# Combining the two probability maps of differential attention on GpSimd, before the turn and the product with the values

## The chip, the cores and the metric

The kernel runs on one core of a Trainium2 chip. The core has five engines with queues of their own: TensorE (PE; PEld is its weight load), VectorE (DVE), ScalarE (ACT), GpSimd (POOL) and SyncE (SP, which issues most transfers). Each works through its own list of instructions in order and waits on semaphores that the others raise. The metric is the device time of one execution in microseconds. Three runs of the kernel before took 1129.92, 1133.12 and 1133.53 us; the median is 1133.12 us.

## The reference, cut to what matters

The program is a trunk of two layers over 128 context tokens and 256 latent tokens (384 rows, three tiles of 128). Layer 1 mixes by a convolution and latent attention, layer 2 by differential attention; each is followed by 32 experts with routing. The change is in layer 2's attention alone:

```python
def attend(q, k, v, scale):              # M independent maps per head, here two
    sc = einsum('bqhmd,bkhmd->bhmqk', q, k) * scale
    p = softmax(sc, axis=-1)
    return einsum('bhmqk,bkhd->bqhmd', p, v)

# diff_mixer
o = attend(q, k, v, DIFF_DK ** -0.5)     # 8 heads, 2 maps, 64 columns for a key, 128 for a value
lam = exp(sum(lambda_q1 * lambda_k1)) - exp(sum(lambda_q2 * lambda_k2)) + lambda_init
o = o[..., 0, :] - lam * o[..., 1, :]
o = rms_norm(o, subln_g) * (1 - lambda_init)
```

The two maps of a head share their values v. Context rows (tile 0) read 128 keys; latent rows (tiles 1 and 2) read 256 latent keys and 128 cached ones. All is float32.

## The kernel before, in words

Each engine has one program, written out by hand; there is no scheduler. PSUM has eight banks, and every piece of work that TensorE leaves in one has a name and a number in `psum_order()`. The number modulo 8 is the bank; before TensorE opens a piece (`opened`), it waits until the piece eight numbers earlier has been read by the engine named in the list ("s" ScalarE, "v" VectorE).

Layer 2's attention has 8 heads x 3 tiles x 2 maps = 48 units. `attention_steps(1)` takes two units in a step, and a head thus takes three steps, one for each tile: tile 0 is small (128 keys), tiles 1 and 2 are large (384 keys). In step s every engine does its part of several units:

- TensorE makes the scores of the two maps of tile s ("S"; the two products use different halves of the rows), turns the two probability maps of step s-1 with products against the identity ("pT", 1 or 3 for a map), and multiplies the turned maps of step s-2 by the values ("o", 1 or 3 for a map).
- VectorE takes the row maximum of both score pieces, copies one of three turned maps out of PSUM, and for each unit of step s-2 forms the reciprocal of the row sum and scales the output; the second map's is multiplied by -lambda and added to the first's.
- ScalarE takes the exponential with the row sum, into one of four buffers of `pbuf`, copies the other turned maps into `pTbuf`, and after each head squares the outputs tile by tile, with sums.
- GpSimd does nothing here. Its work before is the rotation of q and k, its work after is the multiplication by the norm (line 2150).

At the end of the stage ScalarE takes the roots of the 24 sums of squares (line 1448), VectorE multiplies the outputs (line 1654 and after), TensorE turns them and the output projection begins.

In the rows below, line 682 is any matrix product, 691 any turn, 1605 the row maximum, 1614 VectorE's copy of a turned map, 1618 the reciprocal, 1623 and 1630 the scaling of the first and second map's output, 1423 the exponential, 1432 ScalarE's copy of a turned map, 1232 the squares. Line 1499 is a helper for any elementwise product or sum on VectorE.

Of the kernel before, what the change touches and what calls it, by code (L numbers as in the profile page):

```python
# [24 lines left out]
P = 128  # L25
# [112 lines left out]


# [9 lines left out]
def attention_steps(l):  # L149

    n = len(attention_units(l))
    width, lag = ((1, 2), (2, 1))[l]
    for s in range(n // width + lag + 1):
        def units(behind):
            return [u for u in range(width * (s - behind), width * (s - behind) + width) if 0 <= u < n]
        yield (units(0), units(lag), units(lag + 1),
               ADA_AT_STEP.get(s) if l == 0 else None, ADA_AT_STEP.get(s - ADA_LAG) if l == 0 else None,
               [what for what, at in CONV_AT_STEP.items() if l == 0 and at == s])  # L160


def output_heads():


    steps = list(attention_steps(1))
    last_of = {(2 * NT * (h + 1) - 1): h for h in range(HEADS)}
    yield None
    for work in steps:
        yield next((last_of[u] for u in work[2] if u in last_of), None)  # L170

TURNED_READERS = ("sss", "ssv")


def psum_order():
# [9 lines left out]
    for l in range(DEPTH):  # L187
# [33 lines left out]
        for scores, turned, outs, sums, columns, conv in attention_steps(l):  # L221
            for u in scores:
                g.add(("S", l, u), "s")
            for u in turned:
                g.add(("pT", l, u), TURNED_READERS[l][u % 3])
# [73 lines left out]
def hybrid_trunk(nc, ins, tables, outs):  # L299
# [9 lines left out]
    with ExitStack() as ctx:  # L309
# [98 lines left out]
        o_o = a7[:, 0:NT * D].rearrange("p (t n) -> p t n", t=NT)  # L408

# [255 lines left out]
        def _(pe):  # L665
# [151 lines left out]
            def attention(l):  # L817
                units = attention_units(l)
                is_read(pe, ("qT", l, HEADS - 1))
                is_read(pe, ("kT", l, HEADS - 1))  # L820
                for scores, turned, outs, sums, columns, conv in attention_steps(l):
                    for u in scores:

                        h, t, m = units[u]
                        out = opened(("S", l, u))
                        part = slice(0, QK) if l == 0 else slice(DK * m, DK * m + DK)
                        keys = slice(0, P) if t == 0 else slice(P, 4 * P)
                        n = keys.stop - keys.start
                        product(out[:, 0:n], [(qT[part, h, tile(t)], kT[part, h, keys])], True)
                    for u in turned:  # L830
                        n = 1 if units[u][1] == 0 else 3
                        out = opened(("pT", l, u))
                        is_read(pe, ("S", l, u))
                        turn(out, [pbuf[:, u % 4, tile(j)] for j in range(n)])
                    for u in outs:
                        h, t, m = units[u]
                        tiles = [0] if t == 0 else [1, 2, 3]
                        out = opened(("o", l, u))
                        is_read(pe, ("pT", l, u))
                        v = v_e if l == 0 else v_o  # L840
                        w = NOPE if l == 0 else DV
                        product(out[:, 0:w], [(pTbuf[:, u % 4, j, :], v[:, s, w * h:w * h + w]) for j, s in enumerate(tiles)], True)
# [13 lines left out]

            def mixer_out(l):
# [10 lines left out]
                if l == 0:  # L868
                    is_read(pe, ("o", l, NT * HEADS - 1))
# [278 lines left out]
            for l in range(DEPTH):  # L1148
# [6 lines left out]
                attention(l)  # L1155
# [7 lines left out]
        def _(act):  # L1163
# [62 lines left out]
            def output_squares(h):  # L1226

                if h is not None:
                    is_read(act, ("o", 1, 2 * NT * (h + 1) - 1))
# [985 lines left out]
```

## Time and profile before

| | |
|---|---|
| median of three runs | 1133.12 us (1129.92 to 1133.53) |
| span of the profiled execution | 1126.3 us |
| median less span | 6.8 us |
| first scores of layer 2's attention | at 718.93 us |
| first scores of its last tile | at 771.76 us |
| root of the sums of squares | at 780.66 us |
| PE busy over the span | 971.2 us (86%) |
| DVE, ACT, POOL busy | 493.9, 334.2, 137.1 us |

The profile is of one execution, whose span runs from its first to its last instruction; the time that the runs list is longer by what lies around the span. A line of the timeline has the start, the duration of the merged instructions, the engine, the source line, what was written from what, and in brackets how long the engine had been idle and who released it. Ends of matmuls are modelled, so a gap between two starts says more than a duration. Where a VectorE instruction starts before the one ahead of it has ended, the distance of the starts is what it costs the queue.

### The profile page before, as it was taken

The numbers are of one execution on the slowest core, as the hardware profiler recorded it, in microseconds if no ns is written. First come the engines' busy times: TensorE is split into PE (matmuls) and PEld (weight loads), VectorE is DVE, ScalarE is ACT, GpSimd is POOL, SyncE is SP. The second block draws the span as 40 slices with busy tenths as digits, with TensorE's granted clock in tenths as the row PEclk, the third lists the DMA queues.
The fourth block names the chain that finished last, engine by engine and source line by source line (L and its number), as shares of the span: only waits on it lengthen the run. The fifth ranks groups of instructions, "written<-read, shape, count | busy, mean of one in ns | idle before, by whom it ended". The sixth has DMA issues, their size and how long they took to land.

```text
span 1126.3 us, 20777 instructions
## 1 busy us (share of the span) xinstructions
PE 971.2 (86%) x7714; PEld 643.1 (57%) x7714; DVE 493.9 (44%) x1295; ACT 334.2 (30%) x883; POOL 137.1 (12%) x193
## 2 busy tenths in 40 slices
PE   5899889999589888878869999998976898788877
PEld 3456645565445555555548888776544555554554
DVE  2079876531653333333340224587136443233335
ACT  3221353540513222222240101466023322222222
POOL 1400150000311010000010053200022010010000
PEclk8999999999689999989989999998987999999999
DMA  9999745783198999999882333200224999999994
GB/s 351 294 307 352 272 131 195 262 291 112 38 362 359 417 416 416 419 418 418 356 262 79 109 112 120 67 2 2 75 75 182 376 417 417 418 416 418 418 418 159
DMA packets 84912, 302.08 MB, mean 268 GB/s; under 512 B 5540, under 2 KB 34448, under 8 KB 68464
## 3 DMA queue, kind: packets, MB, share of 16 engines
q1 hardware_dynamic: 81584, 291.03, 66.8%
q0 software_dynamic: 2832, 8.61, 2.6%
q10 hardware_dynamic: 432, 1.57, 0.3%
q8 instruction: 42, 0.69, 0.2%
q14 instruction: 22, 0.18, 0.0%
HBM read 291.87 MB, written 9.32 MB: 267 GB/s over the span
## 4 chain that ended last, share of the span: by engine, by line
PE 49%; DMA 28%; DVE 14%; issue 3%; ACT 3%; POOL 1%; SPq 1%; DVEq 0%; ACTq 0%; POOLq 0%
PE banks L682 27%; DMA ring<-in_moe_w_up_dram 27%; PE banks L994 5%; DVE a L1564 5%; PE banks L691 4%; PE banks L1038 3%; PE banks L720 2%; DVE a L1499 2%; PE banks L989 2%; PE banks L1017 1%; DVE rt L1499 1%; PE banks L1057 1%; PE banks L1022 1%; DMA bc<-in_moe_be_dram 1%; DVE xT L1595 1%
## 5 line engine op out<-in xcount | busy, mean ns | idle before, releaser
L682 PE MATMUL banks<-ring,h_and_rows 128*128 128x256 f32 (+1 forms) x720 | 155.3, 379 | 2.3 <-ACT h_and_rows L1210 1.6
L682 PEld LDWEIGHTS banks<-ring,h_and_rows 128*128 128x128 f32 x720 | 136.0, 193 | 22.2 <-DMA ring<-in_ev_w_in_dram 2.4
L1262 ACT ACTIVATE a<-banks 32x256 f32<-32x256 f32 (+1 forms) x208 | 88.2, 424 | 197.3 <-PE banks L1017 98.7
L1595 DVE SCALAR_TENSOR_TENSOR xT<-banks,mod,xT 128x128 f32<-128x128 f32 x352 | 118.5, 409 | 55.8 <-PE banks L1038 55.8
L1038 PE MATMUL banks<-a 128*128 128x384 f32 x352 | 126.9, 504 | 3.7 <-ACT a L1262 3.3
L682 PE MATMUL banks<-h_and_rows,ring 128*128 128x384 f32 x384 | 127.9, 493 | 1.6 <-ACT h_and_rows L1210 1.6
L1499 DVE TENSOR_TENSOR a<-a,banks 64x128 f32<-64x128 f32 (+1 forms) x64 | 21.7, 340 | 237.4 <-ACT a L1245 237.4
L994 PE MATMUL banks<-ring,a 128*32 128x128 f32 x2560 | 91.2, 302 | 39.6 <-DMA ring<-in_moe_w_up_dram 37.6
L994 PEld LDWEIGHTS banks<-ring,a 128*32 128x32 f32 x2560 | 80.3, 122 | 64.4 <-issue 61.3
L682 PEld LDWEIGHTS banks<-h_and_rows,ring 128*128 128x128 f32 x384 | 73.0, 192 | 53.6 <-issue 3.5
L2172 POOL COPY a<-a 128x256 f32 (+1 forms) x60 | 38.7, 645 | 422.1 <-PE banks L994 206.3
L1038 PEld LDWEIGHTS banks<-a 128*128 128x128 f32 x352 | 64.1, 193 | 44.5 <-ACT a L1262 4.2
L989 PE MATMUL banks<-h_and_rows,a 128*64 128x256 f32 x640 | 73.5, 381 | 16.9 <-DMA h_and_rows<-in_moe_w_up_dram 16.8
L989 PEld LDWEIGHTS banks<-h_and_rows,a 128*64 128x64 f32 x640 | 51.1, 137 | 40.3 <-issue 26.5
L1564 DVE SCALAR_TENSOR_TENSOR a<-a,cols 128x399 f32<-128x399 f32 x120 | 66.3, 626 | 0.0
L1245 ACT ACTIVATE a<-banks 64x128 f32<-64x128 f32 (+1 forms) x64 | 19.9, 310 | 155.6 <-PE banks L994 75.7
L1022 PE MATMUL banks<-ring,a 128*32 128x256 f32 x640 | 42.8, 384 | 11.7 <-issue 8.2
L1423 ACT ACTIVATE pbuf<-banks,negmax 128x384 f32<-128x384 f32 (+1 forms) x72 | 36.2, 507 | 43.9 <-DVE negmax L1605 43.3
L682 PE MATMUL banks<-a,pTbuf 128*128 128x128 f32 (+1 forms) x336 | 44.7, 274 | 4.6 <-ACT pTbuf L1432 4.4
L691 PE MATMUL banks<-ident,a 128*128 128x128 f32 (+1 forms) x142 | 25.4, 349 | 24.6 <-DVE a L1499 10.1
L1585 DVE SCALAR_TENSOR_TENSOR xT<-banks,mod,xT 128x128 f32<-128x128 f32 (+1 forms) x32 | 11.9, 413 | 77.6 <-PE banks L682 77.6
L682 PEld LDWEIGHTS banks<-a,pTbuf 128*128 128x128 f32 x336 | 41.2, 191 | 8.0 <-ACT pTbuf L1432 7.5
(292 smaller groups left out, 1131.1 us busy)
## 6 DMA issues: line engine op xcount, KB each, us to landing
ring<-in_ada_w_dram SPq DMA_DIRECT2D x44, 1024.0 KB, 8.6
ring<-in_moe_w_gate_dram SPq DMA_DIRECT2D x44, 1024.0 KB, 16.6
ring<-in_moe_w_up_dram SPq DMA_DIRECT2D x44, 1024.0 KB, 18.6
ring<-in_moe_w_down_dram SPq DMA_DIRECT2D x44, 1024.0 KB, 17.9
h_and_rows<-in_moe_w_gate_dram SPq DMA_DIRECT2D x20, 1024.0 KB, 15.9
h_and_rows<-in_moe_w_up_dram SPq DMA_DIRECT2D x20, 1024.0 KB, 18.0
h_and_rows<-in_moe_w_down_dram SPq DMA_DIRECT2D x20, 1024.0 KB, 16.2
ring<-in_od_w_qkv_dram SPq DMA_DIRECT2D x12, 1024.0 KB, 5.4
```

The source lines that it names most:

```text
L682: mm = pe.matmul(out, lhsT, rhs, start=(k == 0), stop=(k == len(pairs) - 1))
L691: mm = pe.transpose(out[0:w, column:column + r], part, ident[0:r, 0:r])
L989: mm = pe.matmul(work[1][ROWS * k:ROWS * k + ROWS, 0:FF], rows[:, c, :], w[k][:, c, :], start=(c == 0), stop=(c == KD - 1), tile_position= ...
L994: mm = pe.matmul(work[1][q:q + HALF, 0:P], rows[:, c, 0:HALF], w[k][:, c, P * h:P * h + P], start=(c == 0), stop=(c == KD - 1), tile_posit ...
L1022: mm = pe.matmul(work[3][HALF * b:HALF * b + HALF, 0:256], hidT[:, n % BUFFERS, 0, HALF * j:HALF * j + HALF], w[:, D * j + 256 * b:D * j + ...
L1038: mm = pe.matmul(work[4 + 2 * (r % 2) + i][:, 0:TOK], y_pair[q % BUFFERS][:, P * (2 * r + i):P * (2 * r + i + 1)], weights_at[q % BUFFERS] ...
L1262: ins = act.activation(y_pair[q % BUFFERS][row:row + rows, width * b:width * b + width], work[3][rows * b:rows * b + rows, 0:width], ACT.Copy)
L1423: done(act.activation(pbuf[:, u % 4, 0:n], psum(("S", l, u))[:, 0:n], ACT.Exp, bias=negmax[:, u:u + 1], accum_out=rowsum[:, u:u + 1]))
L1499: return ve.tensor_tensor(out=out, in0=a, in1=b, op=op)
L1564: ins = ve.scalar_tensor_tensor(out=conv_acc[:, j, :], in0=src, scalar=w, in1=conv_acc[:, j, :], op0=ALU.mult, op1=ALU.add)
L1595: ins = ve.scalar_tensor_tensor(out=xT[:, c, a:b], in0=work_banks(l)[pair + k][:, a:b], scalar=mcol(l, 5, c, j), in1=xT[:, c, a:b], op0=AL ...
L2172: pool.tensor_copy(teT[n % BUFFERS][:, :, 0:rows], sortedT[:, :, bass.ds(first, rows)]).then_inc(sem("rowsT_ready"), 1)
```

## The change

For each tile the two exponential maps now go side by side into `maps`, a view of buffer a1 that is free by then (the program names it h_and_rows). VectorE forms the reciprocal of both row sums at once and the ratio -lambda x (sum 1)/(sum 2). GpSimd multiplies the second map by the ratio and adds it to the first. The combined map is turned once, multiplied by the values once, and the output is scaled by the reciprocal of the first sum. A new generator, `diff_steps`, gives each engine its order: in step s the scores of tile s, the reciprocal and ratio of tile s-1, the turn of tile s-2 and the product with the values of tile s-3. Of the turned maps VectorE copies that of tile 2, ScalarE the others. The squares of a head's outputs are one ScalarE instruction, and their sums are one VectorE reduction, which stands behind the scaling of tile 1 of the next head. Layer 1's functions keep their work and lose their branches for layer 2.

```diff
+MAPS = 2
+PAIRS_OF_MAPS = HEADS * NT
+TURN_LAG, OUT_LAG = 2, 3
+DIFF_TURNED_BY = "ssv"
+def diff_steps():
+    for s in range(PAIRS_OF_MAPS + OUT_LAG):
+        def pair(behind):
+            return s - behind if 0 <= s - behind < PAIRS_OF_MAPS else None
+        yield pair(0), pair(1), pair(TURN_LAG), pair(OUT_LAG)
...
+        maps = a1[:, :].rearrange("p (b m k) -> p b m k", b=4, m=MAPS)
...
+            def diff_attention():                                    # TensorE
+                for scores, combined, turned, out_of in diff_steps():
+                    if scores is not None:
+                        for m in range(MAPS):
+                            part = slice(DK * m, DK * m + DK)
+                            product(opened(("S", 1, MAPS * scores + m))[:, 0:keys.stop - keys.start],
+                                    [(qT[part, h, tile(t)], kT[part, h, keys])], True)
+                    if turned is not None:
+                        out = opened(("pT", 1, turned))
+                        pe.wait_ge(sem("maps_combined"), turned + 1)
+                        turn(out, [maps[:, turned % 4, 0, tile(j)] for j in range(1 if turned % NT == 0 else 3)])
+                    if out_of is not None:
+                        out = opened(("o", 1, out_of))
+                        is_read(pe, ("pT", 1, out_of))
+                        product(out[:, 0:DV], [(pTbuf[:, out_of % 4, j, :], v_o[:, s, DV * h:DV * h + DV])
+                                               for j, s in enumerate([0] if t == 0 else [1, 2, 3])], True)
...
             def output_squares(h):                                   # ScalarE
-                    for t in range(NT):
-                        k = NT * h + t
-                        mark(act.activation(scratch[:, P * k:P * k + P], o_o[:, t, DV * h:DV * h + DV], ACT.Square, scale=DV ** -0.5,
-                                            accum_out=small[:, 0, k:k + 1]))
+                act.activation(scratch[:, P * NT * h:P * NT * h + P * NT].rearrange("p (t e) -> p t e", t=NT), o_o[:, :, DV * h:DV * h + DV],
+                               ACT.Square, scale=DV ** -0.5).then_inc(sem("output_squares"), 1)
...
+            def diff_attention():                                    # VectorE
+                for scores, combined, turned, out_of in diff_steps():
+                    if scores is not None:
+                        for m in range(MAPS):
+                            ve.tensor_reduce(out=negmax[:, u:u + 1], in_=psum(("S", 1, u))[:, 0:n], axis=AX.X, op=ALU.max,
+                                             negate=True).then_inc(sem("negmax_ready"), 1)
+                    if combined is not None:
+                        link(ve.reciprocal(rinv[:, u:u + 2], rowsum[:, u:u + 2]))
+                        ve.scalar_tensor_tensor(out=rinv[:, u + 1:u + 2], in0=rowsum[:, u:u + 1], scalar=lam[:, 5:6], in1=rinv[:, u + 1:u + 2],
+                                                op0=ALU.mult, op1=ALU.mult).then_inc(sem("ratio_ready"), 1)
+                    if turned is not None and DIFF_TURNED_BY[turned % NT] == "v":
+                        done(ve.tensor_copy(pTbuf[:, turned % 4, 0:n, :].rearrange("p a b -> p (a b)"), psum(("pT", 1, turned))[:, 0:n * P]))
+                    if out_of is not None:
+                        done(ve.tensor_scalar(o_o[:, t, DV * h:DV * h + DV], psum(("o", 1, out_of))[:, 0:DV], rinv[:, MAPS * out_of:MAPS * out_of + 1],
+                                              None, ALU.mult))
+                        if t == 1 and h:
+                            output_sums(h - 1)
+                output_sums(HEADS - 1)
...
+                if l:                                                # GpSimd
+                    for p in range(PAIRS_OF_MAPS):
+                        n = P if p % NT == 0 else 3 * P
+                        pool.wait_ge(sem("ratio_ready"), p + 1)
+                        link(pool.tensor_scalar(maps[:, p % 4, 1, 0:n], maps[:, p % 4, 1, 0:n], rinv[:, MAPS * p + 1:MAPS * p + 2], None, ALU.mult))
+                        pool.tensor_tensor(out=maps[:, p % 4, 0, 0:n], in0=maps[:, p % 4, 0, 0:n], in1=maps[:, p % 4, 1, 0:n],
+                                           op=ALU.add).then_inc(sem("maps_combined"), 1)
```

VectorE's queue around the step of a large tile, before: negmax is the row maximum, the copy is of a turned map, and the last four rows form the outputs of two maps.

```order
L1605 TENSOR_REDUCE negmax<-banks 128x1 [waits filled] x2
L1614 COPY pTbuf<-banks 128x384 [waits filled]
L1618 RECIPROCAL rinv<-rowsum 128x1 [waits read_by_scalar]
L1623 TENSOR_SCALAR a<-banks,rinv 128x128 [waits filled,vector_step]
L1618 RECIPROCAL rinv<-rowsum 128x1 [waits read_by_scalar]
L1499 TENSOR_TENSOR rinv<-rinv,lam 128x1 [waits vector_step]
L1630 SCALAR_TENSOR_TENSOR a<-banks,rinv,a 128x128 [waits read_by_vector,filled,vector_step]
L1605 TENSOR_REDUCE negmax<-banks 128x1 [waits filled] x2
```

The same place after the change, in the step in which tile 2 is turned and tile 1 multiplied; L1698 is the row maximum, L1705 the ratio, L1712 the copy, L1716 the scaling, L1689 the sums of squares.

```order
L1698 TENSOR_REDUCE negmax<-banks 128x1 [waits filled] x2
L1704 RECIPROCAL rinv<-rowsum 128x2 [waits read_by_scalar]
L1705 SCALAR_TENSOR_TENSOR rinv<-rowsum,lam,rinv 128x1 [waits vector_step]
L1712 COPY pTbuf<-banks 128x384 [waits filled]
L1716 TENSOR_SCALAR a<-banks,rinv 128x128 [waits filled]
L1689 TENSOR_REDUCE small<-a 128x3 [waits output_squares]
L1698 TENSOR_REDUCE negmax<-banks 128x1 [waits filled] x2
```

Reciprocal and ratio moved from the output's side to directly behind the next tile's maxima, one scaling is left of two, and in this step the sums of squares have joined the queue ahead of the next maxima.

TensorE's queue around a step of a large tile before: `banks<-a` are scores, `ident,pbuf` turns, `a,pTbuf` products with values.

```order
L682 MATMUL banks<-a 128x384 [waits read_by_vector] x2
L691 MATMUL banks<-ident,pbuf 128x128 [waits read_by_scalar]
L691 MATMUL banks<-ident,pbuf 128x128 x2
L691 MATMUL banks<-ident,pbuf 128x128 [waits read_by_scalar]
L691 MATMUL banks<-ident,pbuf 128x128 x2
L682 MATMUL banks<-a,pTbuf 128x128 [waits read_by_scalar] x2
L682 MATMUL banks<-a 128x128 [waits read_by_vector] x2
```

And after, with the combined map read from h_and_rows:

```order
L693 MATMUL banks<-a 128x384 [waits read_by_scalar] x2
L702 MATMUL banks<-ident,h_and_rows 128x128 [waits maps_combined,read_by_scalar]
L702 MATMUL banks<-ident,h_and_rows 128x128 x2
L693 MATMUL banks<-a,pTbuf 128x128 [waits read_by_scalar]
L693 MATMUL banks<-a 128x384 [waits read_by_scalar] x2
L702 MATMUL banks<-ident,h_and_rows 128x128 [waits maps_combined,read_by_scalar]
L702 MATMUL banks<-ident,h_and_rows 128x128 x2
```

The turns of one map are left of two, and each turn now stands behind a wait for GpSimd, with the next tile's scores queued behind it.

## Rows read from the trace of the kernel before

**Rows 1.** The page's first line.

```profile
span 1126.3 us, 20777 instructions
```

**Rows 2.** Busy time by stretch: stretch, its length, PE, PEld, DVE, ACT, POOL; PE clock, DMA.

```profile
718.90:723.00 4.10, 3.74 (x24) 2.26 (x24) 2.63 (x7) 2.91 (x12) 0.00 (x0) 1.00 0.00 0
730.28:737.54 7.26, 7.26 (x55) 5.63 (x54) 6.37 (x24) 5.12 (x24) 0.00 (x0) 1.00 0.01 2
```

**Rows 3.** Timeline of one head in the middle of the stage, TensorE and VectorE.

```profile
735.45 0.92 PE L682 MATMUL banks<-a 64*128 64x384 f32 x4
...
736.29 0.87 PE L691 MATMUL banks<-ident,pbuf 128*128 128x128 f32 x6
736.39 1.02 DVE L1605 TENSOR_REDUCE negmax<-banks 128x1 f32<-128x384 f32 x2 [0.43 <-PE banks L682]
...
737.00 0.61 PE L682 MATMUL banks<-a,pTbuf 128*128 128x128 f32 x4
737.33 0.55 DVE L1614 COPY pTbuf<-banks 128x384 f32<-128x384 f32 x1
...
737.54 0.49 PE L682 MATMUL banks<-a 64*128 64x128 f32 x4
...
737.80 0.15 DVE L1618 RECIPROCAL rinv<-rowsum 128x1 f32<-128x1 f32 x1
...
737.99 0.35 DVE L1623 TENSOR_SCALAR a<-banks,rinv 128x128 f32<-128x128 f32 x1
...
738.25 0.15 DVE L1618 RECIPROCAL rinv<-rowsum 128x1 f32<-128x1 f32 x1
...
738.44 0.16 DVE L1499 TENSOR_TENSOR rinv<-rinv,lam 128x1 f32<-128x1 f32 x1
...
738.72 1.50 PE L682 MATMUL banks<-a,pTbuf 128*128 128x128 f32 x12
```

**Rows 4.** GpSimd's instructions grouped by shape: count, busy us, mean ns, idle before.

```profile
L2150 POOL TENSOR_TENSOR a<-xT,std 128x384 f32<-128x384 f32 x14 | 14.8, 1091 | 252.9 <-ACT std L1194 252.9
L2102 POOL TENSOR_SCALAR h_and_rows<-a,mod 128x128 f32<-128x128 f32 x16 | 7.0, 443 | 67.0 <-DVE a L1499 36.1 <-DVE mod L1512 30.8
```

**Rows 5.** Timeline, two one-input copies on GpSimd.

```profile
889.68 0.61 POOL L2172 COPY a<-a 128x512 f32 x1 [27.25 <-issue]
890.53 0.40 POOL L2172 COPY a<-a 128x256 f32 x1 [0.24 <-issue]
```

**Rows 6.** Timeline, GpSimd released by a VectorE instruction.

```profile
649.18 3.36 DVE L1499 TENSOR_TENSOR h_and_rows<-h_and_rows,bc 128x3072 f32<-128x3072 f32 x1
...
652.62 1.26 POOL L2069 TENSOR_TENSOR a<-h_and_rows,rope 128x512 f32<-128x512 f32 x1 [66.27 <-DVE h_and_rows L1499]
```

**Rows 7.** Timeline, last scores of the stage to the root of the sums.

```profile
771.76 0.92 PE L682 MATMUL banks<-a 64*128 64x384 f32 x4
...
779.37 1.28 ACT L1448 ACT_TABLE_LOAD   x1
780.66 0.31 ACT L1448 ACTIVATE small<-small,eps 128x24 f32<-128x24 f32 x1
```

**Rows 8.** Timeline, ScalarE squares two times 384 columns in layer 1's end.

```profile
570.38 0.94 ACT L1183 ACTIVATE a<-xT 128x384 f32<-128x384 f32 x2 [3.08 <-DVE xT L1595]
```

**Rows 9.** Timeline, small VectorE instructions while GpSimd multiplies, and afterwards.

```profile
838.78 7.37 POOL L2150 TENSOR_TENSOR a<-xT,std 128x384 f32<-128x384 f32 x7 [127.03 <-ACT std L1194]
...
842.46 0.85 DVE L1499 TENSOR_TENSOR rt<-rt,ramp 128x12 f32<-128x12 f32 x1
...
845.25 1.01 DVE L1499 TENSOR_TENSOR rt<-logits,rt 128x96 f32<-128x96 f32 x1
...
846.58 0.26 DVE L1499 TENSOR_TENSOR rt<-rt,rs 128x96 f32<-128x96 f32 x1
```

**Rows 10.** Busy time by stretch, as in rows 2: five microseconds among layer 2's experts.

```profile
1000.00:1005.00 5.00, 2.42 (x54) 1.57 (x55) 2.00 (x3) 1.98 (x6) 1.26 (x1) 1.00 1.02 417
```

More of the change, by code:

```diff
@@ L146, with attention_steps @@
 CONV_AT_STEP = {"mean": 8, "centre": 8, "squares": 9, "var": 11, "std": 11, "normed": 12}
[L149 to L155, printed above, removed]
+def attention_steps():
+    n = len(attention_units(0))
+    lag = 2
+    for s in range(n + lag + 1):
         def units(behind):
[L157 to L174, printed above, removed]
+            return [s - behind] if 0 <= s - behind < n else []
+        yield (units(0), units(lag), units(lag + 1), ADA_AT_STEP.get(s), ADA_AT_STEP.get(s - ADA_LAG),
+               [what for what, at in CONV_AT_STEP.items() if at == s])
+TURNED_BY = "sss"
 def psum_order():
@@ L220, in psum_order @@
             g.add(("kT", l, h), "v")
-        for scores, turned, outs, sums, columns, conv in attention_steps(l):
+        for scores, combined, turned, out in diff_steps() if l else ():
+            if scores is not None:
+                for m in range(MAPS):
+                    g.add(("S", l, MAPS * scores + m), "s")
+            if turned is not None:
+                g.add(("pT", l, turned), DIFF_TURNED_BY[turned % NT])
+            if out is not None:
+                g.add(("o", l, out), "v")
+        for scores, turned, outs, sums, columns, conv in () if l else attention_steps():
             for u in scores:
@@ L837, in attention @@
                         tiles = [0] if t == 0 else [1, 2, 3]
[L838 to L842, printed above, removed]
+                        out = opened(("o", 0, u))
+                        is_read(pe, ("pT", 0, u))
+                        product(out[:, 0:NOPE], [(pTbuf[:, u % 4, j, :], v_e[:, s, NOPE * h:NOPE * h + NOPE]) for j, s in enumerate(tiles)], True)
                     if sums:
@@ L1154, in _ @@
                 turned_heads(l)
-                attention(l)
+                if l == 0:
+                    attention()
+                else:
+                    diff_attention()
                 mixer_out(l)
@@ L1597, in expert_residual, with attention @@
                 return ins
[L1599 to L1601 removed]
+            def attention(taps):
+                units = attention_units(0)
+                for scores, turned, outs, sums, columns, conv in attention_steps():
                     for u in scores:
                         n = P if units[u][1] == 0 else 3 * P
[L1604 to L1605 removed]
+                        is_filled(ve, ("S", 0, u))
+                        ve.tensor_reduce(out=negmax[:, u:u + 1], in_=psum(("S", 0, u))[:, 0:n], axis=AX.X, op=ALU.max,
```

153 lines of the change are left out of this document (85 added, 68 removed).

## The prediction

> **What bounds the kernel now.** I read the busy times by stretch first, then the timeline of one head, then GpSimd's groups, then the end of the stage. Layer 2's attention runs for some 62 us of a span of 1126.3 us [rows 1, 2, 7], and before and behind it nothing of it overlaps, so what it gains or loses moves everything behind it by as much. Inside, a head takes 7.26 us, and TensorE is busy for all 7.26 of them at a clock of 1.00, VectorE for 6.37, ScalarE for 5.12, GpSimd for none [rows 2]. TensorE's starts show no hole: scores of two maps 0.84 us to the next start, six turns 0.71, two small products 0.54 [rows 3]. So TensorE sets the pace, with VectorE close behind.
>
> **What the change removes.** Per head TensorE loses half of its turns and products. What stays is scores 0.84 twice and at most 0.49, turns 0.36 twice and 0.12, products 0.75 twice (half of 1.50) and 0.27 [rows 3]: 4.8 us. VectorE keeps six maxima at 0.47 (the copy starts 0.94 behind the first of two), has three pairs of reciprocal and ratio at 0.19 each (738.25 to 738.44), one copy 0.47, three scalings 0.26, and a sum over 384 columns, which I price as a maximum over as many, 0.47 [rows 3]: 5.7 us at most, since a third of the maxima are small. Neither reaches 7.26. On busy time alone a head would fall to 5.7.
>
> **What it adds: GpSimd, in a ring.** Each large tile costs GpSimd a multiplication by one number for each row and an addition, both over 384 columns. The addition has a row of the same shape: 1.09 us [rows 4]. The multiplication has none. The same operation over 128 columns with two numbers took 0.443 [rows 4]. Copies with one input took 0.40 over 256 and 0.61 over 512, which is 0.82 ns for a further column [rows 5]; so I take 0.443 + 256 x 0.82 ns = 0.65 us. The bounds are a copy's 0.51 (0.40 + 128 x 0.82 ns) below and the addition's 1.09 above. The second instruction waits for the first on a semaphore; a handover took 0.08 us from VectorE to GpSimd (649.18 + 3.36 = 652.54, start 652.62) [rows 6], which I use for every handover. A large tile then is 0.65 + 0.08 + 1.09 = 1.82 us of GpSimd, a small one about 1.0 (0.443, 0.08 and somewhat more than a third of 1.09), a head 4.6. That too is below 7.26, but it doesn't lie beside the other engines. The turn of a tile waits for GpSimd, and GpSimd for the ratio, which in VectorE's queue stands behind the next tile's maxima; these wait for scores, which in TensorE's queue stand behind an earlier tile's turn.
>
> The ring that takes longest closes once per head. From GpSimd's end with tile 1 of one head to its end with tile 1 of the next:
>
> - handover to TensorE 0.08, turn of tile 1 0.36, product of tile 0 0.27, then scores of the next head's tile 1 until its first maximum can start 0.94 (735.45 to 736.39): 1.65;
> - on VectorE two maxima 0.94, reciprocal and ratio of tile 0 0.38, and then, ahead of the next maxima, the copy of turned tile 2 0.47, the scaling of tile 1 0.26 and the sum of squares 0.47: 2.52;
> - two maxima of tile 2 0.94, reciprocal and ratio of tile 1 0.38, handover 0.08: 1.40;
> - GpSimd with tile 1: 1.82.
>
> Together 7.39 us, against 7.26 now [rows 2 to 6]: 0.13 us more per head, for seven heads 0.9 us. A second ring, with both large tiles on GpSimd one behind the other, is shorter: 2 x 1.82 + handovers 0.16 + turn 0.36 + product 0.75 + scores 0.94 + maxima 0.94 + ratio 0.38 = 7.2. The first head's filling takes about 4 us either way (4.10 now [rows 2]): three scores at once, the maxima of two tiles, a ratio, a small tile on GpSimd.
>
> **The end of the stage.** Now 780.66 - 771.76 = 8.90 us pass from the last scores to the root [rows 7]. After: first maximum 0.94, both 0.94, ratio 0.38, handover 0.08, GpSimd with tiles 1 and 2 3.64 and a handover 0.08, handover 0.08, turn 0.36, copy 0.55 and handover 0.08, product 0.75, scaling 0.35, squares of three tiles in one instruction 0.47 (half of 0.94 [rows 8]), four handovers 0.32, table load 1.28 [rows 7]: 10.3 us, 1.4 more. The sum of the last squares (0.47) lies beside the table load; if the load stood behind it, 0.6 more. What is gained in the squares (three instructions with sums become one) is hidden, as ScalarE is not in the ring.
>
> Sum: 0.9 + 1.4 = +2.3 us. The profiled execution's span is 1126.3, and the median of the runs is 6.8 above it [rows 1]; what lies around the span is untouched, so the median goes from 1133.1 to 1135.4. With the bounds of the multiplication (once per head for seven heads and twice at the end, -0.14 and +0.44 each) the sum is +1.0 to +6.3; a ring off by 0.2 us per head in its small pieces moves either end by 1.4. Its own range is thus 1132.7 to 1140.8.
>
> The Trainium skill (GPSIMD Engine Reference, section 3.1) gives about 1.8 cycles of 1.2 GHz for an element in a tight one-input loop, from which I estimate 0.58 us for 384 columns; with it the sum would be +1.7 us. No row here shows this operation at that length.
>
> **Rivals.**
>
> *Engines alone decide (faster).* If the ring has slack that I don't see, a head takes what VectorE is busy, 5.7 us: 7 x (5.7 - 7.26) = -10.9, and +1.4 at the end: 1123.6 us. For it speaks that every engine's own sum is well below 7.26; against it that the ring's pieces are starts read from the trace, and that nothing in it runs beside anything else. A half of this gain would need 0.8 us out of a ring whose only guessed piece can give 0.14.
>
> *GpSimd holds up VectorE's ratio (slower).* While GpSimd multiplied, VectorE's two-input instructions over 12 and 96 columns took 0.85 and 1.01 us; behind its end one over 96 took 0.26 [rows 9]. The ratio has two inputs of this kind. The place is the ratio of tile 1, which is in the ring: if GpSimd is then in an instruction, it costs about 0.75 us per head: 7 x 0.75 = 5.3, together 1140.7 us. It decides from the point where GpSimd is still busy with tile 0 when VectorE comes to tile 1's ratio. By the ring that is 2.5 us behind tile 0's ratio, and tile 0 takes GpSimd 1.0; the other ratio in the ring, tile 0's, comes 2.6 us behind the start of the preceding tile 2, which takes 1.82, so there the margin is 0.8. Against it speaks this margin; for it, that the margin is gone if the multiplication goes at its upper bound and TensorE is a little quicker. Tile 2's ratio is held, but beside the ring.
>
> The Trainium skill (SBUF — State Buffer, "Who interferes with whom") has the rule behind it: VectorE and GpSimd share a pair of ports as an exclusive lock, and a VectorE instruction with two inputs in SBUF contends with a GpSimd instruction that reads SBUF. By that rule the trace agrees, 0.85 and 1.01 against 0.26 us, and the maxima, copies and scalings, which read PSUM, would go on as before.
>
> *TensorE's clock falls.* TensorE would be busy for about two thirds of the stage. At half the clock the ring grows by its 1.57 us of TensorE: 7 x 1.57 = 11, 2 more at the end, about 1148 us. Against it: among the experts TensorE is busy for 2.42 of 5 us at a clock of 1.00 [rows 10].
>
> **How the numbers follow.** Two runs are told apart from 0.3%, 3.4 us: below 1129.7 is faster, above 1136.5 slower. I give the ring with my prices 0.72, faster engines 0.13, the held ratio 0.12, the clock 0.03. Of the ring's 0.72, about 0.44 lie within 0.3% (its centre is 1.1 us below the upper limit, and its bounds reach further up than down), 0.26 above, 0.02 below. Faster: 0.13 + 0.02 = 0.15. Same: 0.44. Slower: 0.26 + 0.12 + 0.03 = 0.41. For 8 in 10 the range takes the ring's own range, the held ratio with a further 1.8 us, and 2 us downwards for a ring that is shorter than its pieces: 1130.7 to 1142.5.
>
> **What would show it.** In the profile after, a head of 7.2 to 7.8 us, with TensorE idle for a third of it and its turns released by GpSimd; the multiplication on GpSimd at 0.5 to 1.09 us and the addition near 1.09; VectorE's ratio at about 0.2 us in the ring, and at up to 1.0 where GpSimd is running; 10.3 us from the last scores to the root. A head below 6.8 us proves the ring wrong, one above 8 us a held ratio or a fallen clock, which the durations of the ratio and the granted clock tell apart.

## The result, and the profile after

The changed kernel takes 1153.08 us (median of four runs, 1148.96 to 1155.33) against 1133.32 before (four runs, 1129.92 to 1133.92): ratio 1.0184, 95% interval 1.0167 to 1.0201 (the two medians alone give 1.0174). The forecast was 1135.4 in a range from 1130.7 to 1142.5, so the change is slower, by far more than the range allowed.

The span of the profiled execution grew from [rows 1]:

```profile
span 1152.5 us, 20241 instructions
```

That is 26.2 us more. From the first row maximum of the stage to the root of the sums of squares it was 61.24 us before (719.42 to 780.66) and is 83.33 now (725.05 to 808.38), 22.1 more. The stage begins 5.6 us later, which I take for scatter between executions, though that is not shown: in the kernels below, whose instructions ahead of the stage are the same, the first maximum stands anywhere from 718.35 to 723.72, and 725.05 lies 1.3 us behind the last of them. Behind the root 1.5 us are gained.

Busy time by stretch, one head in the middle of the stage (columns as in [rows 2]):

```profile
744.35:754.46 10.11, 7.74 (x35) 5.24 (x34) 6.03 (x17) 4.34 (x15) 5.52 (x6) 0.67 0.00 0
```

A head in the middle takes 10.11 us instead of 7.26. TensorE has a third less work and is yet busy for longer than before, because the granted clock is 0.67 on the mean. Cut finer, the mean falls apart into the two levels:

```profile
749.00:751.60 2.60, 1.59 (x9) 0.89 (x9) 1.16 (x3) 1.47 (x6) 2.40 (x3) 1.00 0.00 0
752.40:758.40 6.00, 6.00 (x24) 4.30 (x24) 3.51 (x11) 2.39 (x9) 1.86 (x3) 0.50 0.01 3
758.60:761.50 2.90, 1.45 (x9) 0.89 (x9) 1.64 (x5) 1.69 (x6) 2.62 (x4) 1.00 0.00 0
```

For 6 us of this head TensorE works without a pause at 1.2 GHz (granted clock 0.50); around that it waits for GpSimd at 2.4 GHz (1.00). TensorE's own timeline, to be read against [rows 3], shows what it did before the clock fell:

```profile
749.94 0.52 PE L702 MATMUL banks<-ident,h_and_rows 128*128 128x128 f32 x3 [1.53 <-POOL h_and_rows L2223]
...
750.61 0.92 PE L693 MATMUL banks<-a 64*128 64x384 f32 x4
752.37 0.88 PE L702 MATMUL banks<-ident,h_and_rows 128*128 128x128 f32 x3 [0.84 <-POOL h_and_rows L2223]
...
754.46 1.65 PE L693 MATMUL banks<-a 64*128 64x384 f32 x4
```

It stood idle for 1.53 us, worked for 1.6, stood idle for 0.84, both times for GpSimd's addition, and then the same shapes take 0.88 instead of 0.52 (turns) and 1.65 instead of 0.92 (scores).

GpSimd's groups answer to [rows 4, 5]: name, shape, count, busy us, mean ns.

```profile
L2222 POOL TENSOR_SCALAR h_and_rows<-h_and_rows,rinv 128x384 f32<-128x384 f32 x16 | 19.9, 1242 | 21.2 <-DVE rinv L1705 20.5
L2223 POOL TENSOR_TENSOR h_and_rows<-h_and_rows 128x384 f32<-128x384 f32 x16 | 15.9, 993 | 1.3
...
L2222 POOL TENSOR_SCALAR h_and_rows<-h_and_rows,rinv 128x128 f32<-128x128 f32 x8 | 4.8, 603 | 17.8 <-DVE rinv L1705 17.8
```

The addition was priced well (0.99 for 1.09), the multiplication not: 1.24 us against 0.65, above even the bound of 1.09. VectorE's ratio of tile 2 is held, as [rows 9] let one fear: it takes 0.77 us once in each of four heads in the middle, and the other tiles' ratios take 0.22 there:

```profile
749.03 0.77 DVE L1705 SCALAR_TENSOR_TENSOR rinv<-rowsum,lam,rinv 128x1 f32<-128x1 f32 x1
...
752.69 0.22 DVE L1705 SCALAR_TENSOR_TENSOR rinv<-rowsum,lam,rinv 128x1 f32<-128x1 f32 x1
```

The chain of waits over one head (start, duration, engine, what, line; a handover or a short piece is left out at each ...):

```profile
748.46 0.47 DVE negmax L1698 x2
...
749.03 0.79 DVE rinv L1705
...
749.91 1.25 POOL h_and_rows L2222
...
751.23 1.00 POOL h_and_rows L2223
...
752.37 0.88 PE banks L702 x3
753.25 2.86 PE banks L693 x10
756.11 0.40 PE banks L702
756.51 2.06 PE banks L693 x10
758.58 0.47 DVE negmax L1698 x2
```

The ring that closes is not the one forecast. It runs through tile 2 (ratio, GpSimd, turn), then TensorE's queue of two products, two pairs of scores and the turn of the next tile 0 between them, then the maxima of the tile 0 after that. 6.20 of its 10.11 us are TensorE at 1.2 GHz.

At the end of the stage 13.3 us pass from the last scores (795.06) to the root, against 8.90 before [rows 7] and 10.3 forecast. The squares take 0.52 (priced 0.47 [rows 8]), the table load 1.28, as priced [rows 7].

### The profile page after: what moved, and what is told of

Its sections match the earlier page's. It is cut to its first block, busy times and chain, and to the rows that moved or that the text cites. A ratio compares the mean times of both kernels' runs of the same rounds, so it can differ in the third digit from the quotient of the medians.

```text
span 1152.5 us, 20241 instructions
## 1 busy us (share of the span) xinstructions
PE 971.6 (84%) x7546; PEld 638.5 (55%) x7546; DVE 488.9 (42%) x1247; ACT 328.1 (28%) x827; POOL 181.1 (16%) x241
## 3 DMA queue, kind: packets, MB, share of 16 engines
q0 software_dynamic: 2832, 8.61, 2.8%
q10 hardware_dynamic: 432, 1.57, 0.3%
## 4 chain that ended last, share of the span: by engine, by line
PE 47%; DMA 28%; DVE 15%; issue 3%; POOL 3%; ACT 3%; SPq 1%; DVEq 0%; ACTq 0%; POOLq 0%
PE banks L693 26%; DMA ring<-in_moe_w_up_dram 26%; PE banks L1027 5%; DVE a L1612 5%; PE banks L702 4%; PE banks L1071 2%; PE banks L731 2%; DVE a L1547 2%; PE banks L1050 1%; PE banks L1022 1%; DVE rt L1547 1%; POOL h_and_rows L2222 1%; PE banks L1090 1%; DMA bc<-in_moe_be_dram 1%; POOL h_and_rows L2223 1%
## 5 line engine op out<-in xcount | busy, mean ns | idle before, releaser
L702 PE MATMUL banks<-ident,h_and_rows 128*128 128x128 f32 (+1 forms) x176 | 36.9, 364 | 32.9 <-POOL h_and_rows L2223 23.1
L702 PEld LDWEIGHTS banks<-ident,h_and_rows 128*128 128x128 f32 (+1 forms) x176 | 27.7, 185 | 48.4 <-issue 43.9
L1055 PE MATMUL banks<-ring,a 128*32 128x256 f32 x640 | 42.8, 384 | 11.7 <-issue 8.2
L702 PE MATMUL banks<-ident,a 128*128 128x128 f32 (+1 forms) x142 | 23.0, 326 | 26.8 <-DVE a L1547 9.6
L693 PE MATMUL banks<-a 64*128 64x128 f32 (+3 forms) x144 | 42.2, 557 | 3.9 <-issue 3.9
L693 PE MATMUL banks<-a,pTbuf 128*128 128x64 f32 (+1 forms) x224 | 41.6, 329 | 4.0 <-ACT pTbuf L1487 3.8
```

Source lines behind the costliest of these rows:

```text
L693: mm = pe.matmul(out, lhsT, rhs, start=(k == 0), stop=(k == len(pairs) - 1))
L702: mm = pe.transpose(out[0:w, column:column + r], part, ident[0:r, 0:r])
L1055: mm = pe.matmul(work[3][HALF * b:HALF * b + HALF, 0:256], hidT[:, n % BUFFERS, 0, HALF * j:HALF * j + HALF], w[:, D * j + 256 * b:D * j + ...
```

## The experiments

The main theory: two terms were wrong, the multiplication's price and TensorE's clock, and the ring itself is right. Rivals: the held ratio carries the loss; another engine or another ring does. Ratios are against the kernel before on the same chip. A turn of the identity is a matmul whose result the next real turn overwrites.

### Six turns of the identity before each wait

```diff
+                        for _ in range(6):
+                            pe.transpose(out[:, 0:P], ident[:, :], ident[:, :])
                         pe.wait_ge(sem("maps_combined"), turned + 1)
```

> Six turns of the identity, into the bank that is open already, stand on TensorE ahead of each wait for GpSimd; results are unchanged. They keep TensorE busy for 0.75 us of each wait at full clock. Theory A (GpSimd's multiplication of 1.24 us and TensorE's half clock for six of ten us in a head both lengthen the ring): the granted clock in the stage goes from 0.67 to about 1.0, the scores that took 1.65 us take 0.92, a head falls from 10.1 to about 8.2 us (the ring 7.4 plus the 0.5 to 1.0 us by which the multiplication is longer than forecast), the run to about 1140 to 1143 us. Rival B (the multiplication and the held ratio alone, the clock is only a consequence that costs nothing): the clock rises, the head stays near 10 us, the run at 1153 us.

Measured: 1139.91 us, ratio 1.0098 (1.0071 to 1.0126). One head:

```profile
749.68:757.90 8.22, 7.19 (x53) 5.25 (x51) 5.39 (x17) 4.35 (x16) 5.51 (x7) 1.00 0.00 1
```

More work for TensorE, and the kernel is 0.8% faster than the changed one: the clock stays at 1.00 from 733.80 to the root (0.82 in the head ahead of that), and the first maximum to the root falls from 83.33 to 71.47 us. So about half of the loss hung on the clock; the other half did not. The head of 8.22 us isn't free of the added work: six of the added turns lie in its chain of waits (0.81 us from 745.46).

### A longer lag

```diff
-TURN_LAG, OUT_LAG = 2, 3
+TURN_LAG, OUT_LAG = 3, 4
```

> The turn of a tile comes three steps behind its scores and the product four, instead of two and three; nothing else changes. Theory A (a ring of waits through GpSimd decides): the ring has a further step of slack, a head falls to what the busiest engine needs, GpSimd with 2 x 2.3 + 1.1 = 5.7 us plus handovers, some 6 to 6.5 us, and with shorter waits the clock stays up; the end of the stage grows by some 2 us; the run at 1127 to 1133 us. Rival C (GpSimd and the ports decide, not the order): the head stays above 8 us and the run above 1140 us.

Measured: 1121.62 us, ratio 0.9927 (0.9908 to 0.9947), faster than before and below the 1127 to 1133 us that were expected. One head:

```profile
735.20:741.05 5.85, 4.97 (x36) 3.32 (x34) 5.60 (x18) 4.16 (x16) 5.48 (x7) 1.00 0.00 0
```

GpSimd is now busy for 5.48 of 5.85 us and sets the pace, and the clock stays at 1.00 in these heads without added work. The same instructions, GpSimd's at the same prices, one step further apart, give 4 us less per head: what cost was the ring and the clock, not any engine's work.

### VectorE combines

```diff
-                        ve.scalar_tensor_tensor(out=rinv[:, u + 1:u + 2], in0=rowsum[:, u:u + 1], scalar=lam[:, 5:6], in1=rinv[:, u + 1:u + 2],
-                                                op0=ALU.mult, op1=ALU.mult).then_inc(sem("ratio_ready"), 1)
+                        link(ve.scalar_tensor_tensor(out=rinv[:, u + 1:u + 2], in0=rowsum[:, u:u + 1], scalar=lam[:, 5:6], in1=rinv[:, u + 1:u + 2],
+                                                     op0=ALU.mult, op1=ALU.mult))
+                        b, n = combined % 4, P if combined % NT == 0 else 3 * P
+                        ve.scalar_tensor_tensor(out=maps[:, b, 0, 0:n], in0=maps[:, b, 1, 0:n], scalar=rinv[:, u + 1:u + 2], in1=maps[:, b, 0, 0:n],
+                                                op0=ALU.mult, op1=ALU.add).then_inc(sem("maps_combined"), 1)
...
-                if l:
-                    for p in range(PAIRS_OF_MAPS):
-                        n = P if p % NT == 0 else 3 * P
-                        pool.wait_ge(sem("ratio_ready"), p + 1)
...
```

The combination stands behind the ratio in VectorE's queue, and GpSimd's loop is gone.

> VectorE combines the maps in one instruction (second map times ratio plus first map) directly behind the ratio, GpSimd does nothing; the order of the steps stays. Theory A: the ring loses 2.3 us of GpSimd, two handovers and the held ratio and gains some 0.6 us, so it is near 6 us and VectorE's own 6.5 to 6.9 us decide; the clock stays at 1.0; the run at 1128 to 1133 us. Rival D (the order of steps and the doubled lag are what costs, whoever combines): the head stays above 8 us, the clock below 0.8, the run above 1142 us.

Measured: 1126.58 us, ratio 0.9976 (0.9955 to 0.9997), at the lag of the changed kernel and below the 1128 to 1133 us expected. The combination is one instruction of 0.62 us on VectorE for 384 columns, with no handover; a head is 6.63 us, VectorE busy for 6.42 of them, clock 1.00. With the two GpSimd instructions out of the ring nothing of the loss is left. The edit takes out the dear multiplication, the held ratio and the waits for GpSimd at once, so it does not tell them apart.

### The multiplication in the form with two operations

```diff
-                        link(pool.tensor_scalar(maps[:, p % 4, 1, 0:n], maps[:, p % 4, 1, 0:n], rinv[:, MAPS * p + 1:MAPS * p + 2], None, ALU.mult))
+                        link(pool.tensor_scalar(maps[:, p % 4, 1, 0:n], maps[:, p % 4, 1, 0:n], rinv[:, MAPS * p + 1:MAPS * p + 2], 0.0, ALU.mult, ALU.add))
```

> GpSimd's multiplication is written with a second operation, an addition of zero, as in the row of the kernel before that took 0.443 us over 128 columns, where this one took 0.60. If the form with one operation is the slow one, the instruction falls to about 0.45 us at 128 and 0.95 at 384 columns and a head gains 0.3 to 0.6 us, the run some 2 to 4 us; if not, 0.60 and 1.24 us stay and so does the time.

Measured: one time of 1144.67 us, so no ratio is formed, and in the profile

```profile
L2222 POOL TENSOR_SCALAR h_and_rows<-h_and_rows,rinv 128x384 f32<-128x384 f32 x16 | 9.4, 585 | 17.0 <-DVE rinv L1705 16.1
```

Adding zero makes the instruction more than twice as fast: 585 ns for 1242 (and 371 for 603 at 128 columns), near the 0.65 that the forecast took from a two-operation row [rows 4]. The same kernel, timed in four runs:

> The kernel with GpSimd's multiplication in the form with two operations and nothing else, looked at once before at 1144.7 us, now timed: it separates the clock from the price the other way round. Theory A (the clock falls by itself, though the forecast's price holds): 1141 to 1146 us, granted clock 0.7 to 0.85 in the heads. Rival (the single time was an outlier and the price is the whole cause): 1130 to 1133.

Measured: 1138.91 us, ratio 1.0097 (1.0063 to 1.0132), somewhat below what was expected, but the fall of the clock is there: 0.83 on the mean from 740 to 780 us. With the price as forecast, the kernel still loses some 10 us. The price alone is therefore not the cause either. This trace has heads at either clock, one behind the other:

```profile
739.98:747.26 7.28, 5.08 (x33) 3.38 (x33) 5.78 (x18) 4.22 (x16) 3.95 (x7) 1.00 0.01 2
747.26:755.89 8.63, 6.54 (x33) 4.25 (x33) 5.99 (x18) 4.22 (x16) 3.97 (x7) 0.80 0.00 1
```

The same instructions at the same GpSimd prices take 7.28 us at 1.00, close to the forecast's head and with no work added, and 8.63 us at 0.80. The head before took 7.36 at 1.00, the two behind 8.52 and 8.70 at 0.80. A ratio is held in the chain of the slower one (0.98 us, at 747.86), but not in the kernel without held ratios below, whose heads at the same place take 7.42 at 1.00 and 8.61 at 0.80.

### Both at once

Edits of the first and the fourth experiment together.

> The changed kernel with both corrections at once: GpSimd's multiplication in the form with a second operation (+0.0, 585 ns at 384 columns by the run before, instead of 1242), and six turns of the identity into the bank that the waiting turn then overwrites, ahead of each wait of TensorE for GpSimd, which keep TensorE's clock up; results are unchanged. Theory A (the forecast's ring through tile 1 is right, with one large tile of GpSimd in it; the wrong terms were the multiplication and the clock): the head falls by exactly one multiplication's saving against the run with the six turns alone, 8.2 - 0.65 = 7.55 us, of which 0.3 are the six turns themselves; clock 1.00; first maximum to root 71.5 - 8 x 0.65 - 0.65 = 65.6, run 1134 +- 1.5 us. Rival B (two large tiles of GpSimd are in the ring): head 6.9, run 1129. Rival C (the multiplication isn't in the ring): head 8.2, run 1140. Rival D (a faster multiplication shifts the order so that the ratio of the ring is held): the ratio at 0.75 to 1.0 us in the ring and a head of 8.2 to 8.5, run about 1140.

Measured: 1131.06 us, ratio 1.001 (0.9992 to 1.0027), 3 us less than theory A expected and between A and B. The critical chain has GpSimd in it in only some heads; in the others TensorE itself, with 18 extra turns per head, is the bound (7.47 us from 739.48 to 746.95). First maximum to root: 63.44 us.

### Both, with the turns before one wait only

```diff
-                        for _ in range(6):
+                        for _ in range(6 if turned % NT == 1 else 0):
```

> As the run with both corrections, but with the six turns of the identity only ahead of the wait for tile 1 of each head, the one wait that stands in the forecast's ring; results are unchanged. They then lie in front of a wait that is longer than they are, and cost the ring nothing. Theory A: if the clock stays at 1.00, the head is the forecast's ring with the measured prices, 7.39 - 0.065 - 0.09 = 7.24 us, and the run about 1132 us, that is the forecast. Rival E (a third of the extra turns doesn't hold the clock): a granted clock of 0.7 to 0.9, a head above 8 us, run 1138 to 1145; then the clock hangs on how much TensorE does in the head and not on the one wait.

Measured: 1129.61 us, ratio 1.0008 (0.9993 to 1.0023); the head is 7.25 us, at a clock of 1.00 until the end of the stage:

```profile
746.15:753.39 7.24, 5.91 (x39) 4.01 (x39) 5.81 (x17) 4.23 (x15) 3.98 (x6) 1.00 0.00 1
```

And its chain of waits, one ring from turn to turn:

```profile
738.90 0.55 PE banks L702 x3
739.44 1.12 PE banks L693 x6
740.56 1.00 DVE negmax L1700 x2
741.57 0.08 DVE rinv L1706
...
741.81 0.55 DVE pTbuf L1714
742.36 0.26 DVE a L1718
742.62 0.46 DVE small L1691
743.08 0.93 DVE negmax L1700 x2
744.01 0.08 DVE rinv L1706
744.11 0.23 DVE rinv L1707
...
744.43 0.60 POOL h_and_rows L2224
745.10 1.00 POOL h_and_rows L2225
746.15 0.55 PE banks L702 x3
```

This is the forecast's ring, piece by piece and in its order: turn of tile 1, product, scores, two maxima, reciprocal, copy, scaling, sum of squares, two maxima, reciprocal and ratio, GpSimd. It was forecast at 7.39 us, which is 7.24 with the measured 0.585 and 1.00 in place of 0.65 and 1.09, and it takes 7.25. Where the clock holds and the price is the one assumed, the forecast's ratio of 1.002 lies in the measured interval.

### Only the turns before one wait

The last edit on the changed kernel, the multiplication left at 1.24 us.

> The changed kernel as it is, with six turns of the identity ahead of TensorE's wait for tile 1 of each head alone (the bank is overwritten by the turn that follows; results are unchanged). It separates the price of the multiplication from the clock: the multiplication is as dear as in the changed kernel (1.24 us at 384 columns), the clock should be held. Theory A (the forecast's ring with that price): head 7.25 + 0.66 = 7.91 us, clock 1.00, first maximum to root 63.1 + 7 x 0.66 + 2 x 0.66 + 0.2 = 69, run 1135 to 1137 us, so the price alone costs 5 to 6 us over the run with both corrections and the clock and what follows from it the rest of the changed kernel's 22. Rival: the longer wait is not covered by six turns, the clock falls, head above 9 us, run 1145 to 1153.

Measured: 1142.9 us, ratio 1.0118 (1.0098 to 1.0139): neither of the two. Where the clock is at 1.00 the head is 8.27 us, not 7.91, and the chain shows why:

```profile
747.92 0.23 DVE rinv L1707
...
748.24 1.25 POOL h_and_rows L2224
...
749.57 0.99 POOL h_and_rows L2225
750.56 1.23 POOL h_and_rows L2224
...
751.87 1.00 POOL h_and_rows L2225
...
753.00 0.52 PE banks L702 x3
753.52 1.56 PE banks L693 x10
755.09 1.00 DVE negmax L1700 x2
```

That is the second ring of the forecast, both large tiles on GpSimd one behind the other. It was put at 7.2 us and set aside as the shorter one, below 7.39. The multiplication enters it twice: 7.2 + 2 x 0.59 - 2 x 0.10 = 8.2 us, and it overtakes the first. The clock held only in part (0.91 on the mean from 740 to 780 us, 1.00 in the heads shown), so the price's share can't be read from this run's time; from the head it is 8.27 - 7.25 = 1.0 us.

### The ratio with one tensor

```diff
-                        ve.scalar_tensor_tensor(out=rinv[:, u + 1:u + 2], in0=rowsum[:, u:u + 1], scalar=lam[:, 5:6], in1=rinv[:, u + 1:u + 2],
-                                                op0=ALU.mult, op1=ALU.mult).then_inc(sem("ratio_ready"), 1)
+                        ve.tensor_scalar(rinv[:, u + 1:u + 2], rowsum[:, u:u + 1], lam[:, 5:6], rinv[:, u + 1:u + 2],
+                                         ALU.mult, ALU.mult).then_inc(sem("ratio_ready"), 1)
```

On the changed kernel, and on the one with two operations:

> The changed kernel with only the ratio written with one tensor and two numbers per row. In the changed kernel the ratio of tile 2 took 0.78 us once per head, in the chain of waits. Theory A: it takes 0.27 us, the head 0.5 us less if the rest of the chain stays as it is, 8 x 0.5 = 4 us: run 1147 to 1150, clock still falling. Rival B (any SBUF operand is held): 0.78 stays, run 1153. Rival C (without the hold TensorE's waits are short enough for the clock): clock 1.00 and head 7.9, run 1135 to 1137.

> As the kernel with two operations, but VectorE's ratio reads one tensor and two numbers per row (tensor_scalar) instead of two tensors. There the ratio took 1.0 us in the chain once in two heads (746.18 and 763.49). Theory A (two tensors from SBUF are what is held): no ratio above 0.3 us, one 0.75 less in two heads, 8 x 0.37 = 3 us less, about 1141 with the clock as before. Rival B (any SBUF operand is held): ratios of 0.8 to 1.0 stay and the time too, 1144. Rival C (the held ratio is also what lets the clock fall, since TensorE waits for it): with it the clock comes back to 1.00 and the head to 7.25, run 1130 to 1132.

Measured: 1150.45 us, ratio 1.0186 (1.0164 to 1.0209), against 1.0184 with the held ratio; and 1139.62, ratio 1.0088 (1.0067 to 1.0109), against 1.0097. The hold goes and the time stays, so the 3 to 4 us that were expected from it did not come. With two operations, the ratio with two tensors, then with one:

```profile
747.86 0.98 DVE L1705 SCALAR_TENSOR_TENSOR rinv<-rowsum,lam,rinv 128x1 f32<-128x1 f32 x1
```

```profile
747.82 0.27 DVE L1705 TENSOR_SCALAR rinv<-rowsum,lam,rinv 128x1 f32<-128x1 f32 x1
```

Every ratio of both kernels is at 0.27 or 0.28 us. What holds the ratio with two tensors is GpSimd's addition, to its end. Of the multiplication with one operation it is mostly free; in the kernel of the run before this one:

```profile
748.24 1.24 POOL L2224 TENSOR_SCALAR h_and_rows<-h_and_rows,rinv 128x384 f32<-128x384 f32 x1 [1.67 <-DVE rinv L1707]
...
748.91 0.22 DVE L1707 SCALAR_TENSOR_TENSOR rinv<-rowsum,lam,rinv 128x1 f32<-128x1 f32 x1
```

Six ratios of that kernel lie wholly within a multiplication, and all six took 0.22 us; against it stands one of 0.55 us in the kernel with the longer lag, at 725.23, just behind the start of a multiplication. The Trainium skill (SBUF — State Buffer, "Who interferes with whom") says that a VectorE instruction with two inputs in SBUF contends with a GpSimd instruction that reads SBUF. By that rule the traces agree for the addition, 0.98 us against 0.27 at the same place, and not for this multiplication, which reads SBUF too; there the measurement decides. But the held ratio is not where the 20 us went: what it gives back does not shorten the head (with two operations and the clock at 1.00, 7.42 us with one tensor and 7.28 with two), and the clock still falls (0.80 on the mean from 740 to 780 us in both).

### The best of them: a longer lag with two operations

Edits of the second and the fourth experiment; the second kernel has the ratio with one tensor too.

> The changed kernel with turns three and products four tiles behind the scores (5.86 us a head before, set by GpSimd at 5.63 busy), and GpSimd's multiplication in the form with a second operation. Theory A: GpSimd falls to 2 x 1.66 + 0.9 = 4.2 us a head and VectorE sets the pace with 5.25 us of its own starts (5.8 less 0.53 for a held ratio), clock 1.00; eight heads at 0.5 us less and 1.3 at the ends: run 1121.6 - 5 = 1116 to 1118 us. Rival B: VectorE's ratio stays held once or twice a head, head 5.8 to 6.4, run 1121 to 1125. Rival C (the ring is still there, one tile longer): 1121 with waits of TensorE for GpSimd.

> As the run with three tiles and two operations, but the ratio on VectorE is written as an operation with one tensor and two numbers per row (tensor_scalar) instead of one with two tensors (scalar_tensor_tensor); the result is the same. Theory A (it is held because it reads two tensors from SBUF while GpSimd works): no ratio above 0.3 us, and the head is shorter by 0.5 us for each ratio held in the run beside it: 1115 to 1117 us if one was held, the same time if none was. Rival B (any VectorE instruction on SBUF operands is held, or the reading of the numbers per row): the ratio is still seen at 0.7 to 1.0 us as often as beside it, same time.

Measured: 1115.95 us, ratio 0.9887 (0.9868 to 0.9905), and 1115.46, ratio 0.9877 (0.9856 to 0.9898). Both beat the kernel before by 1.1 to 1.2%. A head is 5.48 us:

```profile
740.49:745.97 5.48, 5.12 (x35) 3.34 (x35) 4.98 (x19) 4.12 (x15) 3.98 (x7) 1.00 0.02 4
```

TensorE is busy for 5.12 us of it, the clock is full, and no ratio is held in the middle of the stage (0.22 us each), so the second edit had nothing to give and gave nothing.

## Why the prediction was wrong

Two steps of the prediction failed: the price of GpSimd's multiplication, counted once in a ring where the longest one holds it twice, and TensorE's clock, taken to stay at 1.00.

**The multiplication's price, the step that failed first.** The forecast says "so I take 0.443 + 256 x 0.82 ns = 0.65 us", with bounds of 0.51 and 1.09. It is 1.24. The row it started from [rows 4] was of an instruction with two operations, and I took one operation to cost no more; on GpSimd it costs more than twice as much at 384 columns (1242 against 585 ns) and 1.6 times as much at 128 (603 against 371). The upper bound came from an addition with two inputs, on the belief that one input can't cost more than two. The Trainium skill (GPSIMD Engine Reference, section 3.1), from which the forecast's 0.58 us was estimated, agrees with the form with two operations (0.585) and not with the one that the kernel has (1.242), where the measurement decides. The effect is larger than the margin that was allowed, because the second ring holds the price twice: a head of 8.27 us in place of 7.25 at full clock, some 7 us over seven heads. The forecast's own upper bound of 1.09 would have shown it: the second ring would be 7.17 + 2 x 0.44 = 8.05 us, the first 7.39 + 0.44 = 7.83, yet the sum's upper end counts 0.44 once per head. With the clock kept up by six turns before each wait, the runs tell 1.0098 from 1.001, 0.9% or 10 us.

**The clock, the rival set aside.** It got a chance of 0.03 because TensorE stayed at 1.00 with 2.42 us of work in 5 [rows 10]. That row is of another pattern of work. Here TensorE was busy for 7.74 of 10.11 us and yet ran at 1.2 GHz for 6 us of a head, behind two waits of 1.53 and 0.84 us for GpSimd. At 2.4 GHz these 6 us would be 3, so the work alone fills some 4.7 of 10.11 us, an estimate: a share like that of the row, which could not vouch for the clock here. That the clock is a cause and no bystander is shown by the pairs of runs with and without the turns of the identity: 1.0098 against 1.0184, and 1.001 and 1.0008 against 1.0097 with the cheaper multiplication, each time some 10 us for adding work. It is shown as well by the heads of one run with nothing added, 7.28 us at 1.00 and 8.63 at 0.80, or 7.42 and 8.61 where no ratio is held. Its size too was put too low, at 1.57 us a head: half speed stretches all of TensorE's pieces in the ring that then closes, 6.20 us at 1.2 GHz, which are some 3.1 us more than at 2.4. Why the clock falls where it does stays open: in the run with turns before one wait only, heads with waits of 1.63 and 0.77 us for GpSimd kept 1.00.

**The sum.** The two terms are each worth about 10 us and make up the 20 between them. Taking away the clock's fall alone (six turns before each wait) gave 1.0098, the price alone 1.0097, both 1.001, neither 1.0184.

**The ring.** Right as a structure and to 0.1 us in length, once its two conditions were met, but only one of three that take turns: with the dear multiplication it is the second, with the fallen clock the one through tile 2. The statement that the second ring is shorter had a margin of 0.2 us, less than the uncertainty of a price that stands in it twice.

**The held ratio.** That a ratio is held, and for how long (0.77 us, forecast "up to 1.0"), was right. It was tile 2's, which the forecast had seen beside the ring, not tile 1's, and in the changed kernel it lies in the ring that closes. No weight of it is seen all the same: with the hold taken out the ratio is 1.0186 (1.0164 to 1.0209) for 1.0184.

**The end of the stage.** 13.3 us for 10.3. GpSimd's two large tiles take 4.6 instead of 3.7, and the turns and products behind them run at 1.2 GHz: while GpSimd finishes, TensorE has nothing left. Even in the run with both corrections and the turns before one wait, whose heads are at full clock, part of this end was at half, 11.7 us from the last scores (770.88) to the root (782.60):

```profile
776.90:780.30 3.40, 3.40 (x15) 3.14 (x15) 1.37 (x3) 0.00 (x0) 0.00 (x0) 0.50 0.00 0
```

**What lies around the span.** The times of the runs are 1.7 to 1.8 us above their spans (1154.27 for 1152.5). The 6.8 us that were added were mostly the distance of one quick execution from the median; in a difference of two medians they cancel.

Not tried: the same fall of the clock in the kernel before with waits put in, and how much extra work is the least that keeps the clock.

## What to carry to other kernels

Where work is taken from TensorE and its place is filled with waits, price the stage at 1.2 GHz as well, and look for a row of the same pattern of work and waits before the clock is taken for granted. When a ring of waits is nearly as long as the one that is to be replaced, write down every ring with the number of times each uncertain price stands in it, and lengthen the lag between the engines first: one step more turned 1.8% slower into 0.7% faster. A price is taken from a row of the same form of instruction, not only of the same name.

## What the runs showed of the hardware that was not expected

- GpSimd's multiplication by a number per row takes 1242 ns at 128x384 with one operation and 585 ns with a second one that adds zero; 603 and 371 ns at 128x128. The two-tensor addition takes 993 and 452.
- TensorE fell to 1.2 GHz once in each head of 10.11 us, behind waits of 1.53 and 0.84 us with 1.6 us of work between them. With the cheaper multiplication it stayed at 2.4 GHz in the heads of 7.25 us where six turns of the identity stood before one wait; without these turns it stayed there for two heads of 7.36 and 7.28 us and fell in the three behind them (8.52 to 8.70 us).
- A VectorE instruction over 128x1 with two tensors from SBUF, free at 0.22 us, was held to the end of a two-tensor addition on GpSimd that ran when it began, and took up to 1.01 us; within a one-operation multiplication on GpSimd it took 0.22, save once (0.55). With one tensor and two numbers per row it took 0.27 or 0.28 throughout.
